# A decoder layer on eight cores: the norms' blocks transposed by DMA in place of TensorE

### What does this kernel compute?

```python
h = x + 0.5 * swiglu(rms_norm(h, g_ffn1), w_ffn1_in, w_ffn1_out)
u = rms_norm(h, g_mix); proj = u @ w_mix_in          # q, k, v, B, C, xc
attn = sliding_window_attention(rope(q), rope(k), v, sinks)   # window 128
conv = B * causal_depthwise_conv3(C * xc)
h = h + concat(rms_norm(attn), rms_norm(conv)) @ w_mix_out
h = h + memory_cross_attention(rms_norm(h, g_xattn), rms_norm(mem, g_mem), ...)
h = h + 0.5 * swiglu(rms_norm(h, g_ffn2), w_ffn2_in, w_ffn2_out)
out = rms_norm(h, g_final)
```

### Which lines change?

ScalarE issues in step "T", once VectorE has scaled the block, a transposing DMA from the buffer `xn` to the destination, 128 x 1024 bf16 (256 KB). TensorE has no step "T" any more, and the PSUM banks and the copies that belonged to it are gone. A buffer `xn` comes free, and its block is ready, when the transfer has landed.

```diff
+    s_tr = [sig(f"transposed{i}", 16) for i in range(2)]
...
-        def transposes(nk, i):
-            key = ("T", nk, i)
-            b = open_bank(key, "x")
-            t = xn[r_xn.take((nk, i))]
-            for s in seen.need(("xn", nk, i), ("consts",)):
-                e.wait_ge(*s)
-            for kc in range(KC):
-                m = e.transpose(psb(b)[:, kc * 128:(kc + 1) * 128], t[:, kc * 128:(kc + 1) * 128], identb)
-            m.then_inc(*pe_full.tick(("bank", key), ("xnread", nk, i)))
...
-                if kind == "T":
-                    transposes(*a)
-                elif kind == "kx":
+                if kind == "kx":
                     kx_unit(*a)
...
         def transposed(nk, i):
-            key = ("T", nk, i)
             dst, over = n_dst(nk, i)
-            for s in seen.need(("bank", key), *over):
+            slot = r_xn.take((nk, i))
+            prev = r_xn.prev((nk, i))
+            for s in seen.need(("xn", nk, i), *over, ("xnread", *prev) if prev is not None else None):
                 e.wait_ge(*s)
             names = [("u", nk, i)]
             if nk[0] == "FN":
                 names.append(("uF", nk[1], 2 * nk[2] + i))
             if nk[0] == "FH":
                 names.append(("uh",))
-            e.copy(out=dst, in_=psb(B.of(key)).rearrange("p (k c) -> p k c", k=KC)).then_inc(
-                *act_out.tick(("free", key), *names))
+            e.dma_start_transpose(out=dst, in_=xn[slot][:, :]).then_inc(*s_tr[slot].tick(("xnread", nk, i), *names))
```

More of the change, by code:

```diff
@@ L529, in build_program @@
     dve_out = sig("dve_bank_evicted")
-    every = [*s_const, *s_tF, *s_tM, *s_xst, *s_hF, *s_hst, *s_hM, *s_n1, *s_h2, s_gF, s_gM, s_cs, s_csh, s_pos, *s_tab,
+    every = [*s_tr, *s_const, *s_tF, *s_tM, *s_xst, *s_hF, *s_hst, *s_hM, *s_n1, *s_h2, s_gF, s_gM, s_cs, s_csh, s_pos, *s_tab,
              pe_full, pool_root, act_gate, act_norm, act_out, act_prob, act_tab, dve_const, dve_ffn, dve_norm, dve_rope,
```

### What does the profiler show before the change?

One profiled execution on the slowest core, in us unless ns is written; L12 is line 12 of the kernel. 1 busy time (PEld: TensorE's weight loads), 2 busy tenths in 40 slices (PEclk: granted clock), 3 DMA queues, 4 the chain that ended last, 5 costly groups with the idle time before them and its releaser, 6 DMA issues.

```text
span 3059.8 us, 48853 instructions; the slowest of 8 cores (3040.0 to 3059.8 us)
## 1 busy us (share of the span) xinstructions
PE 2850.2 (93%) x15854; PEld 1407.4 (46%) x15854; DVE 1542.7 (50%) x2752; ACT 942.4 (31%) x1968; POOL 574.3 (19%) x1913
## 2 busy tenths in 40 slices
PE   4899899999899999899989999999989999989997
PEld 2545444544454445444534445544444445445443
DVE  2354465455446455564435545475535655644433
ACT  3202333334323233442323324342323432433111
POOL 3100212111121112312111121311112111121103
PEclk9999999999899999999999999999999999989998
DMA  7744765675396556785568455795558657543752
GB/s 157 114 81 70 164 139 124 120 153 104 61 243 107 103 104 128 179 198 88 88 172 188 90 104 101 166 218 109 97 124 200 133 118 155 97 81 93 174 94 74
DMA packets 113863, 391.20 MB, mean 128 GB/s; under 512 B 13648, under 2 KB 15312, under 8 KB 113616
## 3 DMA queue, kind: packets, MB, share of 16 engines
q0 software_dynamic: 67248, 230.95, 46.1%
q1 hardware_dynamic: 46368, 157.13, 15.8%
HBM read 566.90 MB, written 52.04 MB: 202 GB/s over the span
## 4 chain that ended last, share of the span: by engine, by line
PE 79%; issue 5%; DMA 5%; POOL 4%; DVE 4%; ACT 2%; SPq 0%; POOLq 0%; DVEq 0%; ACTq 0%
PE ps L647 73%; PE ps L690 2%; PE ps L782 1%; DMA wt<-w_cx 1%; PE ps L797 1%; DMA xst<-h 1%; DVE xn L1150 1%; POOL sm L1449 1%; PE ps L781 1%; ACT pT L1023 1%; POOL sm L1452 1%; POOL sm L1455 1%; POOL sm L1444 1%; POOL sm L1459 1%; PE ps L784 1%
## 5 line engine op out<-in xcount | busy, mean ns | idle before, releaser
L647 PE MATMUL ps<-uF,wt 128*128 128x512 bf16 x5632 | 1305.3, 384 | 27.9 <-DVE sg L1122 27.8
L647 PEld LDWEIGHTS ps<-uF,wt 128*128 128x128 bf16 x5632 | 549.4, 99 | 668.2 <-issue 64.7
L647 PE MATMUL ps<-wt,act 128*128 128x512 bf16 x2816 | 633.1, 380 | 3.6 <-DMA wt<-w_ffn_out 2.9
L945 ACT ACTIVATE sg<-ps 128x512 f32<-128x512 f32 x374 | 215.8, 577 | 994.7 <-PE ps L647 967.3
L647 PEld LDWEIGHTS ps<-wt,act 128*128 128x128 bf16 x2816 | 274.0, 98 | 320.8 <-issue 11.1
L647 PE MATMUL ps<-uM,wt 128*128 128x512 bf16 x1600 | 376.9, 382 | 16.6 <-DMA wt<-w_cx 5.3
L1122 DVE SCALAR_TENSOR_TENSOR sg<-sg,ps 128x512 f32<-128x512 f32 x374 | 246.6, 659 | 288.0 <-ACT sg L945 287.1
L1137 DVE SCALAR_TENSOR_TENSOR hF<-ps,hF 128x512 f32<-128x512 f32 x256 | 176.1, 691 | 342.9 <-PE ps L647 324.8
L1130 DVE TENSOR_TENSOR act<-sg,ps 128x512 bf16<-128x512 f32 x352 | 242.1, 688 | 164.7 <-PE ps L647 144.9
L647 PEld LDWEIGHTS ps<-uM,wt 128*128 128x128 bf16 x1600 | 149.8, 98 | 187.3 <-issue 23.7
L1475 POOL DMA_DIRECT2D wt<-w_ffn_in x176 | 95.7, 548 | 608.5 <-PE ps L647 415.6
(11 more groups left out here) (161 smaller groups left out, 2389.8 us busy)
## 6 DMA issues: line engine op xcount, KB each, us to landing
wt<-w_ffn_in POOLq DMA_DIRECT2D x176, 512.0 KB, 9.0
wt<-w_ffn_out POOLq DMA_DIRECT2D x64, 512.0 KB, 6.9
hF<-x SPq DMA_DIRECT2D x32, 512.0 KB, 18.8
h<-hF SPq DMA_DIRECT2D x32, 512.0 KB, 11.2
hM<-h SPq DMA_DIRECT2D x32, 512.0 KB, 17.6
wt<-w_cx POOLq DMA_DIRECT2D x32, 512.0 KB, 7.3
wt<-w_mo POOLq DMA_DIRECT2D x32, 512.0 KB, 6.3
wt<-w_xq POOLq DMA_DIRECT2D x32, 512.0 KB, 5.9
```

The costliest lines, as they stand in the source:

```text
L647: m = e.matmul(out, lhsT=a, rhs=b, start=i == 0, stop=i == len(pairs) - 1)
L945: e.activation(out=t[:, 0:n], in_=ps[:, B.of(unit), 0:n], func=AF.Tanh, scale=0.5).then_inc(*act_gate.tick(("sg", unit)))
```

### What were the times without the change?

| | |
|---|---|
| time, median of 3 runs | 3058.97 us (3058.45 to 3087.53) |
| profiled execution: time / span of its slowest core | 3061.32 / 3059.8 us |
| PE (TensorE matmul) busy | 2850.2 us, 93% |
| DVE (VectorE) busy | 1542.7 us, 50% |
| ACT (ScalarE) busy | 942.4 us, 31% |
| POOL (GpSimd) busy | 574.3 us, 19% |
| DMA queue of GpSimd (weights) / of SyncE | 46.1% / 15.8% of 16 engines |
| granted TensorE clock, mean of a core | 0.977 to 0.981 |

### Did it help?

Run time went up by 11.6%.

The kernel takes 3424.74 us (median of 4 runs, 3414.84 to 3477.54) against 3059.59 us; the ratio is 1.116, 95% interval 1.107 to 1.125. The forecast was 3125 us, with 3360 us as the upper end. All ratios and all times that follow leave out the executions in which one die had a lower clock: 3416.17 us is then the median after, and where two are left, both are given.

A forecast was written before the change was run, and what follows sets the result against it. The prediction took TensorE's in-order stream to set the pace where the change acts. About 110 us off and 176 us lost gave about +66 us net on 3059.59 us: 3125 us, range 2965 to 3360 us.

The forecast's parts named there:

- 176 us lost in the 16 norms before projections: Cross-attention-type norms, whose projection needs all four blocks: an 11 us slip in each of 16, 176 us added.
- About 110 us off: TensorE: its transposes (89.9 us for 132 blocks) and some 20 us of their waits go, about 110 us saved.
- 20 us of their waits: TensorE, mainly in the prologue: some 20 of the 99.8 us its transposes waited for the scaled block should go.
- One landing time of 9 to 10 us for all: Each 256 KB transposing transfer: L of 9 to 10 us, estimated a little over the 7.9 us of plain ones.
- twice the landing time less 7.6 us: Norm before a projection: slip of 2L - 7.6 us; refill hides about 4.3 us, projection about 3.3 us.
- A nil slip in the feed-forward norms: Feed-forward norms: many units of slack, so late landings there cost nothing.
- far from the limit: ScalarE: far from limiting the kernel, so removing its copies of 1.01 us a block buys little.
- eight in a row: A block's transfer as eight 128x128 transposes of 1309 ns: estimated landing 10.5 us, net +104 us.

### Why was the prediction wrong?

The direction was right, and so was the mechanism in outline: a landing takes the place of a short copy, and two buffers pass the delay on. The size was not: the forecast added 110 us won on TensorE, 176 us lost in the 16 norms before projections and nothing lost in the feed-forward norms, 66 us more in all; 357 came. The main cause of the slowdown is the transfers, by their late landings and by their long issues: with 116 of the 132 replaced by a copy of two columns, and all else as in the changed kernel, it took 3061.5 and 3066.5 us, with them 3416.2. The two steps that failed are the gain on TensorE and the nil in the feed-forward norms. The steps, one by one:

- **"About 110 us off" by the removal.** TensorE's transposes (90 us) and 20 us of their waits were to go. Wrong. Without those 116 transfers the time is that of the kernel before. The late first job and first mixer norm, still with transfers, cost 37 us; behind them the removal gains about 33. There TensorE no longer waits for scaled blocks (55.8 us before), but waits 89.6 us for VectorE's evictions, 21.9 before: these need ScalarE's tanhs, and ScalarE stands until a block is scaled with the change (243 us in that run) as it did without (314 us). Some 20 us were to be won mainly in the prologue; the first job lost 23.
- **One landing time of 9 to 10 us for all.** The median was 6.5 us, better than forecast, and the mean of the 132, worked out from the trace, 10.5. That the mean came near is owed to the tail: they range from 3.1 us, with nothing else under way, to 44.1. The forecast delay of a norm, twice the landing time less 7.6 us, taken by a mean misses that the late ones come together, just where loads and stores crowd. The queues take turns packet by packet (635 packets of the weights beside 635 of the transposes in 14 us, 2.34 MB beside 0.16), and a block is 66 packets an engine. The longest landings hold more than turns: from 2584 to 2612 us all queues together moved 46 GB/s, 125 over the span; busy stretches of 6 us under 60 GB/s stand on all eight cores here, and on none with plain transfers. Large packets shorten the tail: the same bytes by plain transfers in 256-byte pieces took 3276.9 us with landings of up to 27.9 us, in pieces of 1 and 2 KB 3194.7 and 3202.0 us with up to 18.7 us.
- **A nil slip in the feed-forward norms.** Wrong, and the step that was furthest off. With these norms alone by DMA the kernel took 3248.2 and 3263.2 us, some 192 us more (1.063 times), where the forecast had no loss; with the other norms alone (but for one block, the halo's) 3269.7 us, some 206 us more (1.067 times). The slack counted was that of the units that read the blocks; but VectorE waits for a buffer and ScalarE for the block and the issue, both in order, and the feed-forward evictions behind them stop at once. TensorE waits 305 us for those evictions (27.8 before), three times what the projections wait for landings (100.7).
- **ScalarE "far from the limit".** It is 24% busy, but it stood in issues: up to 22.7 us for one transposing transfer while an earlier one was on its way, 254 us in the 36 that took over 2 us (added up from the trace). With SyncE issuing the same transposes the kernel took 3285.8 us, 130 less. That run frees ScalarE of two things, the long issues and the wait for the scaled block, and it also puts the transposes into the queue of SyncE's loads. The plain 256-byte transfers, issued by ScalarE with that wait but for no more than 1.14 us, took 3276.9 us, about as much; that points to the long issues, but these transfers are without the very slow packets told of below as well, and no run parts this further.

In steps over the kernel before: removal and late start about nothing; plain transfers in long pieces about 134 us, by the waits in order or by the turns that are left, which no run parts; small packets about 79 more; transposing about 139 more. To have SyncE issue the transposes takes off 130, measured by itself.

The Trainium skill says (DMA: Bandwidth & Descriptors, Issuing engines are not separate DMA queues) that DMAs started by different engines run on the same 16 engines and interleave. The trace agrees, to the packet: 635 of ScalarE's transposes beside 635 of GpSimd's weights in 14 us. Its figure of 1309 ns for a 128x128 block by DMA (VectorE: DVE Perf Modes, The three transpose paths) stood in the forecast as eight in a row, an estimate of 10.5 us; the trace doesn't bear the estimate out, for all eight in one transfer land in 3.1 us when alone, and no run here moves a single 128x128 block.

### What carries over to other kernels?

A DMA that takes the place of a short on-chip hand-over is priced by its landing in the worst stretch, among the loads that run there, and by its number of packets as well as its bytes (here a fifth of the packets, with the same bytes, took 79 us off). Count who waits in order behind it: here the engine that refills the buffer and the engine that issues it stopped all their other work. And before counting freed engine time as gain, measure the change with the new work left out; here 67 us less work on TensorE brought about 33 us.

### What was not expected of the hardware?

- A transposing issue takes 1.23 us alone (0.60 us for a plain transfer in the same 256-byte pieces) and up to 22.7 us behind another, with SyncE as the issuer up to 22.4; the plain one took at most 1.14 us on the slowest core.
- While transposes are under way, some packets of other queues take very long: in the trace 172 of the 59,648 larger packets of the weights' queue took over 2 us, the longest 7.9 us; 18 did before, and 6 with plain 256-byte transfers. With SyncE issuing the transposes there were 218, and that kernel was 130 us faster, so they don't carry that difference. They may still cost much: among the cores of the changed kernel the span tends to rise with their number, from 134 on all queues in the core that took 3325.5 us to 298 in the one that took 3413.2, while the cores with plain 256-byte transfers, with 6 to 22 of them, lie between 3261.2 and 3275.0 us. Why they occur, and how much of the 139 us of transposing is theirs, stays open.
